# Row scales on ScalarE, x loaded ahead of w_in, casts moved, and the scan inputs multiplied in two halves

## The chip, the cores and the metric

The kernel runs on the eight cores of one Trainium2 chip. Each core takes one of the eight sequences of the batch (4096 tokens, 1024 features) and runs the whole layer on it; the cores exchange nothing. A core has five engines with instruction queues of their own: TensorE (PE) for matmuls and transposes, VectorE (DVE), ScalarE (ACT), GpSimd (POOL) and SyncE (SP), which issues most DMAs. An engine takes its instructions in program order and waits on semaphores. The metric is the device time in microseconds of the slowest core: a median of 2643.71 over three runs (2643.0 to 2647.42).

## The reference, cut to what matters

```
n = rms_norm(x, attn_norm_g)                    # x * rsqrt(mean(x*x) + eps) * g
proj = n @ w_in                                 # columns q, k, v, xr, gr (512 each)
xc = centred_depthwise_conv(xr)                 # 4 taps, over positions
for each direction (forward, backward):
    r, i = sigmoid(block_diag(xc)), sigmoid(block_diag(xc))
    a = exp(-8 * r * softplus(-lambda))
    u = sqrt(1 - a*a) * (i * xc)
    h[t] = a[t] * h[t-1] + u[t]                 # a scan; backward: from the end
y_lru = gelu(gr) * (h_fwd + h_bwd)
y_attn = differential attention of q, k, v with a relative bias
h = x + concat(y_attn, y_lru) @ w_out
out = rms_norm(h + swiglu(rms_norm(h)))
```

## The kernel before, in words

The program has a start, a front and a main loop, one behind the other. In the **start**, SP loads small constants and the first four tiles of x (128 rows each), POOL loads the X and G columns of w_in (casting f32 to bf16 on the way) and the block-diagonal weights wbd, and an all-engine barrier follows, ahead of which POOL drains its DMAs (line 1327 stands for the barrier). POOL then loads the K, Q and V columns.

The **front** takes the 4096 tokens in eight blocks of 512. A block of four row tiles passes four engines before its projection: ACT squares the rows of x with a running sum (`square`, line 455), POOL makes the inverse root (`rstd`, lines 680 and 683), DVE multiplies the rows by it into nb (`scale`, line 586), PE transposes nb (`turn`, line 398), and DVE copies the result to nT (`take_turned`, line 594). PE then projects 20 groups of eight matmuls (`project`, line 420): four of X, G, K, Q and V each, through four PSUM banks, so that a group waits for the eviction of the one four ahead of it. DVE evicts X and K, ACT evicts G, Q and V.

The recurrent part runs one and two blocks behind. In loop round b the X of block b-1 is convolved on DVE (`convolve`, lines 571 and 575), POOL casts it (line 690), PE multiplies it by the gates' weights (`gates`, lines 430 and 433, eight pairs p, two PSUM banks), ACT takes two tanh and an exp of each pair (lines 487, 492, 500), DVE makes the gated input IX (line 611), and POOL squares the decay into W (line 701). In round b+1 ACT takes the square root of W in place (line 478), DVE multiplies W by IX (`inputs_of_scan`, line 553), and scans the forward half (line 562); the backward half of W, called u, is stored to HBM and scanned in the main loop.

The order of each engine's work is written out by hand, in the loops of the functions below. DVE's order in a round: four X evictions, edges, the product of W and IX, then four times a scan, a convolution and (in the later three) a K eviction, with two scales among them; the last K eviction; then eight gated inputs, with the copies to nT and the other two scales among them. PE's order is the 20 projections with the gates behind the groups that `GATES_AFTER` names and the transposes behind those that `TURN_AFTER` names. ACT's order: square roots, G evictions, four squares, then the groups from 10 on with their evictions and gates. The tanh of line 492 writes one of two buffers, so that of pair p waits for the gated input of pair p-2. POOL's `cast_pieces` copies the weights of the later matmuls from f32 to bf16 in HBM by DMA, four pieces in each round, 46 in all; pieces 24 to 45 are w_down. SP stores the backward half of a, then u, then h, G, K, loads two tiles of x, stores Q, loads two more, stores V. POOL writes the backward rows of W only once the store of u of the block before has landed.

The **main loop** is a list of steps that a planner lays out before the program is built: one step is one tile of 128 keys for one unit of 512 queries and one head, 1024 steps, with output projection and feed-forward work packed between them by planned costs and due steps. Keys and values come in chunks of eight steps through three buffers; SP loads the first three chunks during the last rounds of the front, and the fourth once all stores of the front have landed and the first loads of the main loop have been issued. In the first 128 steps only attention runs. POOL casts the rest of w_down at steps 0, 32, 64 and 96; SP loads w_down at step 124.

Of the kernel before, what the change touches and what calls it, by code (L numbers as in the profile page):

```python
# [10 lines left out]
ALU = mybir.AluOpType  # L11
# [219 lines left out]
TURN_AFTER = {11: 0, 13: 1, 15: 2, 17: 3}  # L231
XR = 4
# [10 lines left out]
def pool_consts(k, pool):  # L243
    load_w_in(k, pool, ("X", "G"))
    pool.dma_start(out=k.wbd[:], in_=k.wbd_d).then_inc(k.d_wbd, 16)


def sp_consts(k, sp):
    sp.dma_start(out=k.prm[:], in_=k.prm_d).then_inc(k.d_prm, 16)
    sp.dma_start(out=k.lamv[:], in_=k.lamv_d).then_inc(k.d_prm, 16)  # L250
    sp.dma_start(out=k.ident[:], in_=k.ident_d).then_inc(k.d_prm, 16)
    for m in range(4):
        load_x_first(k, sp, m)
    sp.wait_ge(k.d_prm, 48)
# [195 lines left out]
def act_front(k, act):  # L450
# [51 lines left out]

    for m in range(4):
        square(m)
    for b in range(NB + 2):
        if b >= 2:
            roots(b - 2)
        for s in range(4):
            if b < NB:
                evict(b, 4 + s)  # L510
        for s in range(4):
            if b + 1 < NB:
                square(4 * (b + 1) + s)
        if b == 1:
            act_bias(k, act)
        for idx in range(10, GROUPS):
            if b < NB and idx >= 12:
                evict(b, idx)
            if 1 <= b <= NB and idx in GATES_AFTER:
                gates(b - 1, GATES_AFTER[idx])  # L520


def dve_front(k, dve):
# [26 lines left out]
    def inputs_of_scan(b):  # L550
        dve.wait_ge(k.s_root, 2 * (b + 1))
        dve.wait_ge(k.s_ix, 8 * (b + 1))
        dve.tensor_tensor(out=k.W[:], in0=k.W[:], in1=k.IX[:], op=ALU.mult).then_inc(k.s_u, 1)
        if b:
            dve.wait_ge(k.s_scan, NH * b)
            dve.wait_ge(k.d_hst, 16 * b)
            dve.tensor_copy(out=k.H[:, :, 0:1], in_=k.H[:, :, TB:TB + 1]).then_inc(k.s_carry, 1)
        dve.wait_ge(k.s_u, b + 1)
        dve.wait_ge(k.s_carry, b + 1)

# [19 lines left out]

    def scale(m):
        dve.wait_ge(k.d_xt[m % XR], 16 * (m // XR + 1))
        dve.wait_ge(k.s_rstd, m + 1)
        if m >= 2:
            dve.wait_ge(k.s_tr, m - 1)
        dve.tensor_scalar(out=k.nb[m % 2][:], in0=k.xt[m % XR][:], scalar1=k.stat[:, NT + m:NT + m + 1],  # L586
                          scalar2=None, op0=ALU.mult).then_inc(k.s_nb, 1)
# [16 lines left out]
    def gated_input(b, p):  # L604
# [4 lines left out]
        if b and p == 0:  # L609
            dve.wait_ge(k.s_u, b)  # L610
# [4 lines left out]
    for m in range(4):  # L615
        scale(m)
        if m:
            take_turned(m - 1)
    take_turned(3)
# [3 lines left out]
    for b in range(NB + 2):  # L623
# [13 lines left out]
        for c in range(4):  # L637
# [6 lines left out]
            if c >= 1 and b < NB:  # L644
                evict(b, 8 + c - 1)
                if b + 1 < NB and c >= 2:
                    scale(4 * (b + 1) + c - 2)
# [5 lines left out]
        for p in range(8):  # L653
            if 1 <= b <= NB:
                gated_input(b - 1, p)
            if b + 1 < NB and p % 2 == 1:
                take_turned(4 * (b + 1) + p // 2)
                if p < 5:
                    scale(4 * (b + 1) + 2 + p // 2)
# [15 lines left out]
def pool_front(k, pool):  # L675
# [34 lines left out]
    for b in range(NB + 1):  # L710
# [6 lines left out]
        if late:  # L717
            cast(b - 1, 1)
            cast_pieces(k, pool, 4 * (b - 1), 4 * (b - 1) + 2)
# [9 lines left out]
        if late:  # L729
            for p in range(2, 8):  # L730
                square_of_decay(b - 1, p)
            cast_pieces(k, pool, 4 * (b - 1) + 2, 4 * b)
# [496 lines left out]
def pool_main(k, pool):  # L1229
# [21 lines left out]
    for step in range(PLAN.steps):  # L1251
# [4 lines left out]
        if step % 32 == 0 and step < BSTEP:  # L1256
            pool.wait_ge(k.s_p, step + 1)
            cast_pieces(k, pool, 32 + 4 * (step // 32), 36 + 4 * (step // 32) if step < 96 else 24 + FC)


def build_nc():
# [5 lines left out]
    with es:  # L1267
# [35 lines left out]
        k.s_win = sem("weights_scaled")  # L1303
        k.s_fill, k.s_free, k.s_tanh, k.s_ss, k.s_rr = sem("filled"), sem("taken"), sem("tanh"), sem("sum_sq"), sem("rstd_h")
# [130 lines left out]
```

## Time and profile before

| what | value |
|---|---|
| median of three runs | 2643.71 us |
| the profiled execution | 2641.77 us, span of its slowest core 2640.7 us |
| spans of the eight cores | 2629.5 to 2640.7 us |
| PE, DVE, ACT, POOL busy in the span | 2362.7, 1307.7, 1477.6, 278.0 us |
| the front, from the first projection to the first scores | 50.1 to 490.9 us |
| DMA | 356.53 MB moved, mean 135 GB/s |

The busy times are of the slowest core. PE is busy for 89% of the span, but the ends of matmuls are modelled, and the mean runs over stages that differ. All times in the rows below count from the first instruction of that core.

### The profile page before, as it was taken

What the parts mean: (1) busy time and instruction counts of PE and PEld (TensorE: products, weight loads), DVE (VectorE), ACT (ScalarE), POOL (GpSimd) and SP (SyncE); (2) the same over time, 40 slices, a digit from 0 to 9 for tenths busy, and PEclk for the clock granted to TensorE, in tenths of its full rate; (3) what the DMA queues carried; (4) which work ended last, traced back from release to release, by engine and by line L of the source; (5) the groups of instructions that cost most, each with busy time, mean ns of one, the idle gap of its engine ahead of it and who ended that gap; (6) DMA issues with size and microseconds to landing.
All of it is one profiled execution on the core that took longest, in us unless ns stands there. A gap on an engine that the chain in (4) does not pass through costs nothing.

```text
span 2640.7 us, 48941 instructions; the slowest of 8 cores (2629.5 to 2640.7 us)
## 1 busy us (share of the span) xinstructions
PE 2362.7 (89%) x17030; PEld 1230.3 (47%) x17030; DVE 1307.7 (50%) x1803; ACT 1477.6 (56%) x1597; POOL 278.0 (11%) x416
## 2 busy tenths in 40 slices
PE   3988786468899989998999999999999999999898
PEld 1433332235455545554555555545554555555443
DVE  2567775433544354445444544554445443544443
ACT  1566565769556556655665566556655665566210
POOL 1333432200000010001000000100000000000100
PEclk9999898689899999999999999999998999999999
DMA  8367986755545344433553355245533552453152
GB/s 157 96 193 170 183 193 146 198 153 149 167 122 151 96 145 143 149 107 112 156 149 106 108 152 160 95 115 147 146 107 86 157 151 92 124 140 108 65 144 64
DMA packets 319900, 356.53 MB, mean 135 GB/s; under 512 B 15400, under 2 KB 241832, under 8 KB 318672
## 3 DMA queue, kind: packets, MB, share of 16 engines
q1 hardware_dynamic: 312512, 328.22, 43.2%
q0 software_dynamic: 7152, 25.17, 6.6%
q8 instruction: 147, 2.41, 0.4%
q14 instruction: 89, 0.73, 0.1%
HBM read 319.67 MB, written 78.23 MB: 151 GB/s over the span
## 4 chain that ended last, share of the span: by engine, by line
PE 76%; DVE 9%; issue 7%; ACT 4%; POOL 1%; SPq 1%; DMA 1%; DVEq 0%; ACTq 0%; POOLq 0%
PE ps_x L1015 25%; PE ps_o L967 16%; PE ps_x L1021 12%; PE ps_s L954 11%; PE ps_pj L420 6%; PE ps_x L1006 4%; ACT sb_PT L1054 2%; DVE sb_XC L575 2%; DVE sb_H L562 1%; DVE sb_PT L1138 1%; DVE sb_XC L571 1%; PE ps_x L1010 1%; ACT sb_P L1049 1%; DVE sb_kst L538 0%; PE ps_x L954 0%
## 5 line engine op out<-in xcount | busy, mean ns | idle before, releaser
L1054 ACT ACTIVATE sb_PT<-ps_s,sb_farb 128x1024 bf16<-128x1024 f32 x788 | 881.4, 1119 | 608.1 <-PE ps_s L954 607.7
L1015 PE MATMUL ps_x<-sb_n2T,sb_wr 128*128 128x512 bf16 x2816 | 706.8, 385 | 17.7 <-DVE sb_ga L1099 12.0
L967 PEld LDWEIGHTS ps_o<-sb_vr,sb_PT 128*128 128x128 bf16 x8192 | 548.0, 100 | 258.8 <-issue 66.4
L967 PE MATMUL ps_o<-sb_vr,sb_PT 128*128 128x129 bf16 x8192 | 652.6, 224 | 14.7 <-DVE sb_PT L1138 10.7
L954 PE MATMUL ps_s<-sb_qb,sb_kr 64*128 64x512 bf16 x1920 | 383.0, 394 | 73.6 <-ACT sb_PT L1054 40.9
L1015 PEld LDWEIGHTS ps_x<-sb_n2T,sb_wr 128*128 128x128 bf16 x2816 | 236.5, 98 | 352.5 <-issue 145.3
L1099 DVE SCALAR_TENSOR_TENSOR sb_ga<-sb_tg,ps_x 128x512 f32<-128x512 f32 x176 | 120.7, 686 | 465.3 <-ACT sb_tg L1062 465.2
L1021 PE MATMUL ps_x<-sb_wd,sb_actT 128*128 128x512 bf16 x1408 | 348.1, 381 | 0.0
L1138 DVE TENSOR_TENSOR sb_PT<-sb_P,sb_strip 128x1024 bf16<-128x1024 f32 x184 | 224.2, 1224 | 210.1 <-ACT sb_P L1049 109.3
L1049 ACT ACTIVATE sb_P<-ps_s 128x1024 f32<-128x1024 f32 x172 | 176.7, 1028 | 160.3 <-PE ps_s L954 152.7
L420 PE MATMUL ps_pj<-sb_nT,sb_win 128*128 128x512 bf16 x1024 | 241.1, 393 | 20.1 <-DVE sb_win L601 8.6
L1021 PEld LDWEIGHTS ps_x<-sb_wd,sb_actT 128*128 128x128 bf16 x1408 | 118.7, 97 | 163.4 <-issue 54.2
L954 PEld LDWEIGHTS ps_s<-sb_qb,sb_kr 64*128 64x128 bf16 x1920 | 95.9, 93 | 184.6 <-issue 98.1
L420 PEld LDWEIGHTS ps_pj<-sb_nT,sb_win 128*128 128x128 bf16 x1024 | 102.2, 101 | 148.6 <-issue 40.2
L1062 ACT ACTIVATE sb_tg<-ps_x 128x512 f32<-128x512 f32 x176 | 104.1, 592 | 112.6 <-PE ps_x L1015 112.6
L1105 DVE SCALAR_TENSOR_TENSOR sb_hblk<-ps_x,sb_hblk 128x512 f32<-128x512 f32 x64 | 44.1, 690 | 229.1 <-PE ps_x L1021 229.1
L1103 DVE TENSOR_TENSOR sb_actT<-sb_ga,ps_x 128x512 bf16<-128x512 f32 x176 | 120.4, 684 | 17.8 <-PE ps_x L1015 8.3
L1236 POOL TENSOR_SCALAR sb_rs<-sb_var 128x4 f32<-128x4 f32 x32 | 12.2, 383 | 1087.6 <-DVE sb_var L1166 1087.6
L1243 POOL TENSOR_SCALAR sb_rr<-sb_ss 128x1 f32<-128x1 f32 x64 | 17.3, 271 | 814.0 <-DVE sb_junkm L1110 814.0
L1089 DVE TENSOR_TENSOR sb_hblk<-sb_hblk,ps_x 128x512 f32<-128x512 f32 x64 | 43.9, 686 | 88.8 <-PE ps_x L1006 88.8
L398 PE MATMUL ps_ptr<-sb_ident,sb_nb 128*128 128x128 bf16 x256 | 23.1, 244 | 72.0 <-DVE sb_nb L586 72.0
L701 POOL TENSOR_TENSOR sb_W<-sb_A 128x512 f32<-128x512 f32 x64 | 74.5, 1165 | 78.2 <-ACT sb_A L500 76.8
(100 smaller groups left out, 1830.6 us busy)
## 6 DMA issues: line engine op xcount, KB each, us to landing
sb_wr<-w_gate_b SPq DMA_DIRECT2D x88, 512.0 KB, 4.7
sb_wr<-w_up_b SPq DMA_DIRECT2D x88, 512.0 KB, 6.0
sb_vr<-v_s SPq DMA_DIRECT2D x128, 260.0 KB, 4.0
sb_kr<-k_s SPq DMA_DIRECT2D x128, 256.0 KB, 3.2
sb_strip<-gvx_scr SPq DMA_DIRECT2D x32, 576.5 KB, 5.9
sb_xt<-x SPq DMA_DIRECT2D x32, 512.0 KB, 8.2
sb_hblk<-x SPq DMA_DIRECT2D x32, 512.0 KB, 5.1
sb_wr<-w_out_b SPq DMA_DIRECT2D x32, 512.0 KB, 4.8
```

The costliest lines, as they stand in the source:

```text
L420: m = pe.matmul(k.pj[n % 4][:], lhsT=lhs, rhs=rhs, start=(j == 0), stop=(j == DC - 1))
L954: m = pe.matmul(out[:, w, :], lhsT=kc[rows, cols], rhs=k.qb[u % 2][rows, :], start=True, stop=True)
L967: m = pe.matmul(out_region(k, r), lhsT=k.PT[g % NPT][:, w, s * P:(s + 1) * P], rhs=vc[:, kt % KT_CHUNK, 0:129], start=(kt == 0 and r % 3 = ...
L1006: m = pe.matmul(bank(k, g), lhsT=lhs, rhs=slot[:].rearrange("p (e n) -> p e n", e=4)[:, e % 4, :], start=(e == 0), stop=(e == DC - 1))
L1015: m = pe.matmul(bank(k, g), lhsT=slot[:].rearrange("p (j n) -> p j n", j=DC)[:, j, cols], rhs=k.n2T[:, j, :], start=(j == 0), stop=(j == D ...
L1021: m = pe.matmul(bank(k, g), lhsT=k.actT[:, f, g.a * P:(g.a + 1) * P], rhs=k.wd[:, f, g.b * TB:(g.b + 1) * TB], start=(f == 0), stop=(f == ...
L1049: act.activation(out=k.P32[n % 2][:], in_=src, func=AF.Exp).then_inc(k.s_p, 1)
L1054: act.activation(out=k.PT[g % NPT][:], in_=src, func=AF.Exp, bias=k.farb[:, h, side:side + 1]).then_inc(k.s_p, 1)
L1062: act.activation(out=k.tg[m % 2][:], in_=bank(k, g), func=AF.Tanh, scale=0.5).then_inc(k.s_tanh, 1)
L1099: dve.scalar_tensor_tensor(out=k.ga[:], in0=k.tg[m % 2][:], scalar=1.0, in1=bank(k, g), op0=ALU.add, op1=ALU.mult).then_inc(k.s_free, 1)
L1103: dve.tensor_tensor(out=k.actT[:, g.a, :], in0=k.ga[:], in1=bank(k, g), op=ALU.mult).then_inc(k.s_free, 1)
L1138: dve.tensor_tensor(out=k.PT[g % NPT][:], in0=k.P32[NEAR_BEFORE[g] % 2][:], in1=k.strip[u % 2][:, J:J - TB:-1].unsqueeze(1).to_broadcast([ ...
```

## The change

Row scales leave DVE for ACT: `scale` becomes an activation (a copy with a scale of its own for each row) in ACT's order, at the start behind the squares and later ahead of the gates of groups 10, 11, 14 and 16. The first x loads go ahead of the constants on SP, and POOL waits for them before it loads w_in. The product of W and IX is split: the forward half stays where it was, the backward half goes behind the convolutions, ahead of the last K eviction, with the store of u behind it. The last round of the front casts nothing; those four pieces of w_down and the rest are cast at steps 8, 24, 40, 56, 72 and 88 of the main loop, three at a time.

```diff
+SCALE_BEFORE = {10: 0, 11: 1, 14: 2, 16: 3}
 def pool_consts(k, pool):
+    for i in range(4):
+        pool.wait_ge(k.d_xt[i], 16)
     load_w_in(k, pool, ("X", "G"))
 def sp_consts(k, sp):
+    for m in range(4):
+        load_x_first(k, sp, m)
     sp.dma_start(out=k.prm[:], in_=k.prm_d).then_inc(k.d_prm, 16)
...
-    for m in range(4):
-        load_x_first(k, sp, m)
 # act_front
+    def scale(m):
+        act.wait_ge(k.s_rstd, m + 1)
+        if m >= 2:
+            act.wait_ge(k.s_tr, m - 1)
+        act.activation(out=k.nb[m % 2][:], in_=k.xt[m % XR][:], func=AF.Copy,
+                       scale=k.stat[:, NT + m:NT + m + 1]).then_inc(k.s_nb, 1)
     for m in range(4):
         square(m)
+        if m:
+            scale(m - 1)
+    scale(3)
...
+            if b + 1 < NB and idx in SCALE_BEFORE:
+                scale(4 * (b + 1) + SCALE_BEFORE[idx])
             if 1 <= b <= NB and idx in GATES_AFTER:
                 gates(b - 1, GATES_AFTER[idx])
 # dve_front: scale() and its calls are gone
-        dve.tensor_tensor(out=k.W[:], in0=k.W[:], in1=k.IX[:], op=ALU.mult).then_inc(k.s_u, 1)
+        dve.tensor_tensor(out=k.W[:, 0:NH, :], in0=k.W[:, 0:NH, :], in1=k.IX[:, 0:NH, :], op=ALU.mult).then_inc(k.s_uf, 1)
...
+    def inputs_of_backward(b):
+        dve.tensor_tensor(out=k.W[:, NH:2 * NH, :], in0=k.W[:, NH:2 * NH, :], in1=k.IX[:, NH:2 * NH, :],
+                          op=ALU.mult).then_inc(k.s_u, 1)
...
+        if b >= 2:
+            inputs_of_backward(b - 2)
         if b < NB:
             evict(b, 11)
 # pool_front
-            cast_pieces(k, pool, 4 * (b - 1), 4 * (b - 1) + 2)
+            cast_pieces(k, pool, 4 * (b - 1), 4 * (b - 1) + (2 if b < NB else 0))
...
-            cast_pieces(k, pool, 4 * (b - 1) + 2, 4 * b)
+            cast_pieces(k, pool, 4 * (b - 1) + 2, 4 * b if b < NB else 4 * (b - 1) + 2)
 # pool_main
-        if step % 32 == 0 and step < BSTEP:
+        if step % 16 == 8 and step < 8 * 15:
             pool.wait_ge(k.s_p, step + 1)
-            cast_pieces(k, pool, 32 + 4 * (step // 32), 36 + 4 * (step // 32) if step < 96 else 24 + FC)
+            cast_pieces(k, pool, 28 + 3 * (step // 16), min(31 + 3 * (step // 16), 24 + FC))
```

## Rows read from the trace of the kernel before

**Rows 1.** Page, part 4: the chain that ended last, by engine.

```profile
PE 76%; DVE 9%; issue 7%; ACT 4%; POOL 1%; SPq 1%; DMA 1%; DVEq 0%; ACTq 0%; POOLq 0%
```

**Rows 2.** Chain of waits: block starts (start us, us, engine, tile, line).

```profile
137.40 7.08 PE ps_pj L420 x32
...
295.01 7.08 PE ps_pj L420 x32
...
348.69 7.08 PE ps_pj L420 x32
...
400.67 7.08 PE ps_pj L420 x32
```

**Rows 3.** Timeline of a block: start us, us, engine, line, operation [idle before].

```profile
270.56 1.48 POOL L701 TENSOR_TENSOR sb_W<-sb_A 128x512 f32<-128x512 f32 x1
...
271.06 2.06 DVE L562 TENSOR_TENSOR_SCAN sb_H<-sb_A,sb_H,sb_W 128x512 f32<-128x512 f32 x1
...
271.39 1.01 PE L398 MATMUL ps_ptr<-sb_ident,sb_nb 128*128 128x128 bf16 x8 [6.62 <-DVE sb_nb L586]
...
272.20 3.31 PE L420 MATMUL ps_pj<-sb_nT,sb_win 128*128 128x512 bf16 x8
...
278.95 0.69 ACT L492 ACTIVATE sb_ti<-ps_pg,sb_cst 128x512 bf16<-128x512 f32 x1 [2.12 <-DVE sb_IX L611]
...
279.79 0.38 PE L433 MATMUL ps_pg<-sb_XCb,sb_wbd 128*128 128x512 bf16 x1 [1.91 <-ACT sb_ti L492]
...
286.83 0.59 ACT L472 CAST sb_vst<-ps_pj 128x512 bf16<-128x512 f32 x1 [1.30 <-PE ps_pj L420]
```

**Rows 4.** Groups by line, 0:420 us (count; busy us, mean ns; idle).

```profile
L586 DVE TENSOR_SCALAR sb_nb<-sb_xt,sb_stat 128x1024 bf16<-128x1024 f32 x32 | 27.1, 848 | 6.6 <-POOL sb_stat L683 6.6
...
L553 DVE TENSOR_TENSOR sb_W<-sb_W,sb_IX 128x4096 f32<-128x4096 f32 x6 | 26.6, 4426 | 0.0
...
L455 ACT ACTIVATE sb_junk<-sb_xt 128x1024 bf16<-128x1024 f32 x32 | 33.8, 1056 | 25.1 <-PEq L1327 22.6 <-ACT sb_junk L455 0.4
...
L701 POOL TENSOR_TENSOR sb_W<-sb_A 128x512 f32<-128x512 f32 x48 | 55.9, 1166 | 63.6 <-ACT sb_A L500 63.6
...
L398 PE MATMUL ps_ptr<-sb_ident,sb_nb 128*128 128x128 bf16 x256 | 23.1, 244 | 72.0 <-DVE sb_nb L586 72.0
```

**Rows 5.** Barrier's line: POOL's drain (ns min/median/max, start us).

```profile
L1327 POOLq DRAIN  x1: 27234/27234/27234, 3.3 to 3.3; - x1
```

**Rows 6.** Tile wbd: its load from issue to landing.

```profile
DMA to landing us min/median/max: 25.6/25.6/25.6
```

**Rows 7.** DMA queues, 0:60 us: packets, MB, share of 16 engines.

```profile
q0 software_dynamic: 5367, 5.72, 67.8%
q1 hardware_dynamic: 1680, 4.56, 24.0%
```

**Rows 8.** Timeline of the start, columns as in rows 3.

```profile
36.35 0.56 POOL L683 TENSOR_TENSOR sb_stat<-sb_stat,sb_mhalf 128x1 f32<-128x1 f32 x1
...
40.97 0.75 DVE L586 TENSOR_SCALAR sb_nb<-sb_xt,sb_stat 128x1024 bf16<-128x1024 f32 x1
```

**Rows 9.** Timeline of block 1, columns as in rows 3.

```profile
116.84 0.38 PE L430 MATMUL ps_pg<-sb_XCb,sb_wbd 128*128 128x512 bf16 x1 [1.42 <-ACT sb_tr L487]
```

**Rows 10.** Timeline of block 8, columns as in rows 3.

```profile
479.77 2.33 DVE L611 SCALAR_TENSOR_TENSOR sb_IX<-sb_ti,sb_XC 128x512 bf16<-128x512 bf16 x3
...
492.50 1.28 ACT L478 ACT_TABLE_LOAD   x1 [1.26 <-POOL sb_W L701]
```

**Rows 11.** Window 480:490: PE, PEld, DVE, ACT, POOL busy, clock, DMA share.

```profile
480.00:490.00 10.00, 5.24 (x9) 0.94 (x9) 5.63 (x7) 9.45 (x16) 7.35 (x7) 0.50 0.30 110
```

**Rows 12.** Tile u, 140:510 us: eight stores, issue to landing.

```profile
DMA to landing us min/median/max: 4.4/9.9/18.4
```

**Rows 13.** Chain of waits, 497:550 us: last store of h.

```profile
507.18 10.95 DMA h_s<-sb_H
```

**Rows 14.** Waits, 513:560 us (us in total, times, longest).

```profile
PE ps_s L954 <- DMA sb_vr<-v_s: 21.9, 1, 21.9
```

More of the change, by code:

```diff
@@ L557, in inputs_of_scan @@
             dve.tensor_copy(out=k.H[:, :, 0:1], in_=k.H[:, :, TB:TB + 1]).then_inc(k.s_carry, 1)
-        dve.wait_ge(k.s_u, b + 1)
+        dve.wait_ge(k.s_uf, b + 1)
         dve.wait_ge(k.s_carry, b + 1)
+    def inputs_of_backward(b):
+        dve.tensor_tensor(out=k.W[:, NH:2 * NH, :], in0=k.W[:, NH:2 * NH, :], in1=k.IX[:, NH:2 * NH, :],
+                          op=ALU.mult).then_inc(k.s_u, 1)
     def scan(b, c):
@@ L579, in convolve @@
         t.then_inc(k.s_xc, 1)
[L581 to L587, printed above, removed]
     def take_turned(m):
@@ L609, in gated_input @@
         if b and p == 0:
+            dve.wait_ge(k.s_uf, b)
             dve.wait_ge(k.s_u, b)
@@ L615, in dve_front @@
     for m in range(4):
[L616 to L619, printed above, removed]
+        take_turned(m)
     dve_bias(k, dve)
@@ L645, in dve_front @@
                 evict(b, 8 + c - 1)
-                if b + 1 < NB and c >= 2:
-                    scale(4 * (b + 1) + c - 2)
+        if b >= 2:
+            inputs_of_backward(b - 2)
         if b < NB:
@@ L657, in dve_front @@
                 take_turned(4 * (b + 1) + p // 2)
-                if p < 5:
-                    scale(4 * (b + 1) + 2 + p // 2)
 def cast_pieces(k, pool, first, last):
@@ L1303, in build_nc @@
         k.s_win = sem("weights_scaled")
+        k.s_uf = sem("scan_input_forward")
         k.s_fill, k.s_free, k.s_tanh, k.s_ss, k.s_rr = sem("filled"), sem("taken"), sem("tanh"), sem("sum_sq"), sem("rstd_h")
```

## The prediction, made before the changed kernel ran

> **What bounds the kernel now.** I read the page first, then the chain of waits, the groups by line, and the timeline of the front. The chain is mostly TensorE (PE) and hardly ScalarE (ACT) or VectorE (DVE) [rows 1], but that is a mean over two programs in a row: the front (projections, gates, scans) and the main loop. The change is in the front, so I read that alone. In its steady part a block of 512 tokens starts every 52.0 or 53.7 us: 295.01 to 348.69 is 53.68, 348.69 to 400.67 is 51.98, and from 137.40 to 400.67 there are five such periods, 263.3 us together, so three of the short kind and two of the long [rows 2]. Inside a block PE stops twice. The first stop is 6.62 us, ahead of the transposes, which wait for the scaled rows nb from DVE; the second is 1.91 us, where the gate matmul waits for ACT's tanh (line 492), which itself waited 2.12 us for DVE's gated input IX [rows 3]. The reader is to see that both stops have one owner: DVE runs without a gap from the last X eviction to the first IX (product into W, scans, convolutions, evictions, two scales), and IX comes last in that order. After each first stop the eight matmuls that follow take 3.31 us, where eight at full clock take 8 x 0.22 = 1.8: they run at 1.2 GHz instead of 2.4 [rows 2, 3]. In the group table the idle time ahead of the transposes, 72.0 us, is all put down to the scale: 33 of it are these stops in five blocks, the rest is the start [rows 3, 4].
>
> **The start.** A barrier ends when POOL's drain does: it begins at 3.3 and lasts 27.2 us, as the last of its loads (wbd) takes 25.6 us to land [rows 5, 6]. The squares stand behind the barrier, so an earlier x helps nothing by itself. Work of the DMA engines: in the first 60 us the software queue took 0.678 x 60 / 5.72 = 7.1 us per MB and the hardware queue 0.240 x 60 / 4.56 = 3.2 [rows 7]. Ahead of the barrier stand five software loads of 0.52 MB (18.6 us) and four x loads (6.6 us), 25.2 together. Now they start side by side; after the change POOL waits for x and the two go in series. If the engines are full the total stays and only a second start-up shows; if the overlap was free, all of x is added. Ends 0 and 6.6; I take 1.0, near the lower end, because 25.2 of work nearly fills the drain. The Trainium skill says (DMA: Bandwidth & Descriptors, Issuing engines are not separate DMA queues) that transfers from every issuing engine run on the same 16 engines and interleave; by that rule the order buys nothing and the sum would have 0 to 1 here, and the landing of wbd at the very end of the drain agrees.
>
> Behind the barrier, row scales were DVE's (0.75 alone, the fourth from 40.97 to 41.72); the first inverse root is ready at 36.35 + 0.56 = 36.91 [rows 8]. On ACT I price a scale like a square of the same shape, 1.06 [rows 4]; no row shows a scale there, the ends are 0.85 (DVE's mean) and 1.3. ACT's queue is square 0, 1, scale 0, square 2, scale 1, square 3, scale 2, scale 3: behind 36.91 stand six operations, 6.4 us, and about 0.3 of hand-overs (an estimate), so the last nb is there at 43.6 and not 41.72: **+1.9** (ends 1.0 and 3.5). The bias matmuls and all that follows on PE stand behind it, so nothing hides it.
>
> **Block 0** costs nothing: PE waits for the scaled weights there. **Block 1**: scale 0 goes ahead of the first gate tanh, for which PE already waits [rows 9], 1.0 whole. Scale 1 is mostly hidden behind PE's own matmuls, 0.2. Scales 2 and 3 add 2.0 to ACT's order in the second half, where it now idles 1.3 us for PE (the wait at 286.83 in a later block is the same one [rows 3]), so 0.7 and some 0.3 of hand-overs come through: **+2.2** (ends 0.9, the first alone, and 4.0, all four).
>
> **Five steady blocks.** DVE's way to IX loses two scales of 0.85 [rows 4] = 1.7 (the other two came behind IX). The product stays on that way: its forward half goes ahead of the scans, its backward half behind the convolutions but still ahead of the last K eviction and of IX. Two halves of 4.43 cost perhaps 0.1 more than the whole. The third gain: the fourth scan took 2.06 where POOL's square (270.56 to 272.04) stood across its start [rows 3]; DVE will come about 1 us earlier against POOL, so I credit 0.4 (ends 0 and 0.8). The Trainium skill has a rule for this (SBUF — State Buffer, SBUF: two separate sides): a DVE operation with two SBUF inputs and a GpSimd operation take a shared port pair by exclusive lock. By that rule the scan would be let in first and the credit is 0.8 or more, five times 0.4 off the sum; the row's excess agrees with a lock.
>
> So IX is 1.7 - 0.1 + 0.4 = 2.0 earlier. The wait of PE for nb goes, but what is late next is the tanh that waits for IX: PE arrives there some 5 us sooner and stops for about 6.5 us in one piece. Behind it ACT has two scales more (2.0) less its idle 1.3: 0.7 of the gain goes. 5 x (-2.0 + 0.7) = -6.5. Then the clock: a stop of 6.6 us was followed by matmuls at 1.2 GHz, and now that stop stands right ahead of the half of the block that sets its end. The long period is the one in which that half starts slow, at a price of 53.68 - 51.98 = 1.7 [rows 2]. I let all five be long: three more than now, +5.1. Together **-1.4**. Ends: -6.5 - 3.4 = -9.9 if all five are short; 5 x (-1.6 + 2.0) + 5.1 = +7.1 without the credit and with no slack on ACT.
>
> **Block 7** has no scales; the two halves of the product stand on the same way, **+0.1**. **Block 8**: the same, IX stays at 479.77 [rows 10]. But u is stored only behind the backward half, from about 479.8 on, and POOL's seven squares behind its first (1.17 each by the mean, 8.2 [rows 4]) write into W and wait for that store to land. POOL is done at 492.5 now (the table load follows it) [rows 10]. The store took 4.4 at its shortest, 9.9 in the median, 18.4 at its longest [rows 12]; ends 479.8 + 4.4 + 8.2 = 492.4, nothing, and with 18.4 506.4, +13.9. DMA engines are 0.30 busy from 480 to 490 [rows 11] and two casts are gone from this block, so I stay near the short end, 5.3: **+0.8**. In steady blocks the same store starts at 33 of 52 us, and the squares end with the last decay anyway: nothing up to a landing of 12.
>
> **The last stores.** PE waits 21.9 us in the main loop for a load that SP issues behind all the stores of the front [rows 14]; the last, of h, is issued at 507.18 and takes 10.95 to land [rows 13]. So what counts is that landing, and an ACT that enters the main loop sooner or later is hidden under 21.9 us. Now u is stored four scans ahead of h; after, both megabytes leave together some 0.5 later. Alone 2 x 4.4 = 8.8 [rows 12], so 1.6 sooner; on top of each other 10.95 + 4.4, so 5 later. Six casts are gone from just ahead and three come at the main loop's step 8, beside these stores: no sure sign. I take **+0.9**. The moved casts of w_down end at step 88, far ahead of their use at step 124.
>
> **The sum.** 1.0 + 1.9 + 2.2 - 1.4 + 0.1 + 0.8 + 0.9 = +5.5 on the profiled execution's 2641.77 (span 2640.7), so 2647.3. That execution is 1.9 below the median of the runs shown, 2643.71; against the median it is 2649.2. Its own range is 2644 to 2655.
>
> **Rivals.**
> (a) The wait for nb was the real bound and nothing takes its place: PE gets 6.62 back in each of five blocks. The rest of the sum is +6.9, ACT's share +3.5: 6.9 + 3.5 - 33.1 = -22.7, 2621. For it speaks that the 72.0 us all name the scale; against it that the second stop comes from IX at the end of the same gapless DVE order. It decides from where IX is 3.1 us earlier per block (15.5 / 5) instead of 2.0. Chance 0.12, all of it faster.
> (b) PE comes out of its one stop at 2.4 GHz: -9.9 for the blocks, 2640.7. For: three of five second halves do so now. Against: they come out of 1.91 us, not 6.6. Chance 0.12 (0.03 of it faster).
> (c) The late store of u holds POOL: at a landing of 15 us the tail pays 479.8 + 15 + 8.2 - 492.5 = 10.5 instead of 0.8, 2658.9; it decides from some 5 us in block 8 and 12 in steady blocks. Against: the idle DMA engines [rows 11]. Chance 0.12.
> (d) ACT's scales are hidden in the start and in block 1: 5.5 - 4.1 = +1.4, 2645.1. Against: ACT's order, in which PE waits for the end of it both times [rows 8, 9]. Chance 0.09.
>
> **Numbers.** The forecast keeps 0.55. 0.2%, or 5.3 us, is about what a measurement of this kernel can tell from no change; 0.33 of the forecast lies above that, 0.22 below. Slower 0.33 + 0.12 = 0.45; same 0.22 + 0.09 + 0.09 = 0.40; faster 0.15. Leaving out (a) and the far end of (c) and the bounds, the range is 2639 to 2661.
>
> **What would show it.** After: PE's transposes without a wait for nb, and one stop of 6 to 7 us at line 433 <- ACT's tanh <- DVE's IX, followed by matmuls at about 0.4 us; periods near 52.5; the first projection 2 to 4 us later; block 1 some 2 us longer; POOL's second square waiting for the store of u; h landing about when it does. Wrong, if the stop at line 433 is under 3 us, if the periods fall below 50, or if POOL's wait runs into the square roots.

## The result, and the profile after

The changed kernel takes 2662.46 us in the median of five runs (2662.25 the fastest) against 2644.68 of the kernel before beside it: a ratio of 1.0062 with a 95% interval of 1.0047 to 1.0076, so slower by some 16 us. The forecast was 2649.2 (2639 to 2661): the direction held, the size was three times too small. Runs in which half of the chip's cores had a lower clock are left out of all ratios here; of one experiment (e5) too few were left for a ratio. The profiled execution took 2662.41, with a span of 2661.4.

Stages are read from single executions, on the profiled core and as medians over the eight cores. A block's period goes from its first X eviction to the next block's; "last round" goes from the first X eviction of block 7 to the 25th exponential of the main loop, the one behind TensorE's wait of 21.9 us [rows 14].

| stage, us | forecast | profiled cores | median of 8 cores |
|---|---|---|---|
| barrier (start of the first square) | +1.0 | 30.84 to 34.26, +3.4 | 29.8 to 33.0, +3.3 |
| first square to first projection | +1.9 | 19.27 to 21.15, +1.9 | 22.9 to 24.8, +1.9 (to its eviction) |
| block 0 | 0 | 42.49 to 48.42, +5.9 | 42.6 to 45.0, +2.4 |
| block 1 | +2.2 | 43.43 to 46.38, +3.0 | 43.4 to 46.4, +2.9 |
| five steady blocks | -1.4 | 263.3 to 267.9, +4.7 | 259.9 to 267.9, +8.0 |
| last round | +1.8 (0.1 + 0.8 + 0.9) | 143.1 to 153.7, +10.6 | 143.8 to 151.0, +7.2 |
| behind it | 0 | 2094.9 to 2085.8, -9.0 | 2088.5 to 2089.1, +0.7 |

The column of the profiled cores adds up to 20.5, against 20.6 between the two profiled executions. The medians add up to 26.4, more than the 16 to 18 of the runs: medians of stages need not add up, and the slowest core alone sets the time. The last row of the profiled cores is no gain of the change: the kernel before has cores at 2082.8 there, the changed kernel at 2091.6. Block 0 depends on the core more than on the kernel: before the change two cores took 47.7 and six 42.5 to 42.9; after it, cores lie from 43.5 to 48.4.

The page of the changed kernel, the chain by engine (it answers rows 1) and one group of part 5:

```profile
PE 77%; DVE 7%; issue 6%; ACT 5%; DMA 1%; POOL 1%; SPq 1%; DVEq 0%; ACTq 0%; POOLq 0%
...
L708 POOL TENSOR_TENSOR sb_W<-sb_A 128x512 f32<-128x512 f32 x64 | 75.4, 1193 | 108.4 <-DMA u_s<-sb_W 67.3
```

DVE has lost two points in the chain. POOL's squares, whose idle time was put down to ACT before [rows 4], now wait 67.3 us for the store of u: the wait that the change adds is there and large. POOL's share of the chain is 1% before and after, so these waits are hardly on the path.

The start (answers rows 5 and 8). First the DMA line of 0 to 60 us in 40 slices of 1.5 us, before and after:

```profile
DMA  0459999999999999993000599999999999999999
```

```profile
DMA  0589599302969999999995003999999999999999
```

Then POOL's loads and drain, and ScalarE's scales, in the changed kernel:

```profile
11.88 3.20 POOL L240 DMA_DIRECT2D sb_win<-w_in  x4 [11.19 <-DMA sb_xt<-x]
```

```profile
L1335 POOLq DRAIN  x1: 20345/20345/20345, 13.6 to 13.6; - x1
```

```profile
40.42 1.15 ACT L510 ACTIVATE sb_nb<-sb_xt,sb_stat 128x1024 bf16<-128x1024 f32 x1 [3.77 <-POOL sb_stat L690]
...
45.88 1.15 ACT L510 ACTIVATE sb_nb<-sb_xt,sb_stat 128x1024 bf16<-128x1024 f32 x1 [0.15 <-POOL sb_stat L690]
```

In the line of after, three slices (10.5 to 15 us) stand at 3, 0 and 2: x has landed, and the first packets of w_in are still to come. Before, the engines are full from slice 3 on until 27 us, some 3.5 us ahead of the drain's end. Three slices that are some eight tenths empty make 1.5 x (0.7 + 1.0 + 0.8) = 3.8 us; that is the size of the 3.4. The hole differs from core to core: core 0 has three slices at 0.8, 0.1 and 0.4 there (2.6 us), and its first square starts 2.4 us later. Of each pair of neighbouring cores one starts its first square at 31.0 to 32.0 and the other at 34.1 to 34.5, where the eight lay between 29.1 and 30.8 before; no run here shows why. The Trainium skill's rule (DMA: Bandwidth & Descriptors, Issuing engines are not separate DMA queues) speaks of transfers that interleave; here the wait takes the interleaving away, and the measurement decides.

A steady block (answers rows 3), the timeline from 281 to 299 us:

```profile
283.65 1.30 DVE L581 TENSOR_TENSOR_SCAN sb_H<-sb_A,sb_H,sb_W 128x512 f32<-128x512 f32 x1
...
283.83 1.95 POOL L708 TENSOR_TENSOR sb_W<-sb_A 128x512 f32<-128x512 f32 x1
...
284.87 1.19 DVE L590 TENSOR_SCALAR sb_XC<-sb_XT,sb_prm 128x512 f32<-128x512 f32 x1
...
289.15 2.37 DVE L577 TENSOR_TENSOR sb_W<-sb_W,sb_IX 128x2048 f32<-128x2048 f32 x1
...
293.65 0.59 PE L436 MATMUL ps_pg<-sb_XCb,sb_wbd 128*128 128x512 bf16 x1 [6.92 <-ACT sb_ti L495]
...
294.88 3.62 PE L423 MATMUL ps_pj<-sb_nT,sb_win 128*128 128x512 bf16 x8
...
298.60 0.60 ACT L471 ACTIVATE sb_qst<-ps_pj 128x512 bf16<-128x512 f32 x1 [2.04 <-PE ps_pj L423]
```

TensorE's two stops of 6.62 and 1.91 [rows 3] have become one of 6.92, as forecast. Behind it eight matmuls take 3.62, half the clock, and now ScalarE, which is to evict them, waits 2.04 for them. So the half clock sits in the stretch that sets the block's end. In the kernel before, the matmuls at half clock came behind the first stop, while VectorE was still on its way to the gated input; TensorE stopped for another 1.91 behind them, so they cost nothing.

The end of the front (answers rows 10, 13 and 14): chain of waits, POOL's squares and casts, TensorE's wait.

```profile
529.89 17.48 DMA h_s<-sb_H
```

```profile
506.12 8.36 POOL L708 TENSOR_TENSOR sb_W<-sb_A 128x512 f32<-128x512 f32 x7 [6.07 <-DMA u_s<-sb_W]
532.23 1.51 POOL L679 DMA_DIRECT2D w_down_b<-w_down  x3 [17.75 <-ACT sb_PT L1061]
```

```profile
PE ps_s L961 <- DMA sb_vr<-v_s: 28.8, 1, 28.8
```

The last store of h takes 17.48 instead of 10.95, and TensorE waits 28.8 instead of 21.9 behind it. Three casts are issued 2.3 us after that store.

### The profile page after: what moved, and what is told of

It reads as the page before. It is cut to its first block, busy times and chain, and to the rows that moved or that the text cites. A ratio compares the mean times of both kernels' runs of the same rounds, so it can differ in the third digit from the quotient of the medians.

```text
span 2661.4 us, 48931 instructions; the slowest of 8 cores (2650.1 to 2661.4 us)
## 1 busy us (share of the span) xinstructions
PE 2357.9 (89%) x17030; PEld 1224.7 (46%) x17030; DVE 1278.8 (48%) x1779; ACT 1510.3 (57%) x1629; POOL 276.9 (10%) x416
## 4 chain that ended last, share of the span: by engine, by line
PE 77%; DVE 7%; issue 6%; ACT 5%; DMA 1%; POOL 1%; SPq 1%; DVEq 0%; ACTq 0%; POOLq 0%
PE ps_x L1022 24%; PE ps_o L974 15%; PE ps_x L1028 12%; PE ps_s L961 11%; PE ps_pj L423 8%; PE ps_x L1013 4%; ACT sb_PT L1061 2%; DVE sb_XC L594 1%; DVE sb_PT L1145 1%; DVE sb_H L581 1%; DVE sb_W L577 1%; DMA h_s<-sb_H 1%; ACT sb_ti L495 1%; ACT sb_P L1056 1%; ACT sb_tr L490 1%
## 5 line engine op out<-in xcount | busy, mean ns | idle before, releaser
L623 DVE SCALAR_TENSOR_TENSOR sb_IX<-sb_ti,sb_XC 128x512 bf16<-128x512 bf16 x64 | 46.3, 732 | 89.4 <-ACT sb_ti L495 89.2
L708 POOL TENSOR_TENSOR sb_W<-sb_A 128x512 f32<-128x512 f32 x64 | 75.4, 1193 | 108.4 <-DMA u_s<-sb_W 67.3
L1096 DVE TENSOR_TENSOR sb_hblk<-sb_hblk,ps_x 128x512 f32<-128x512 f32 x64 | 43.9, 686 | 87.8 <-PE ps_x L1013 87.8
```

## The experiments

All with the profile's stages as medians over eight cores, in us; the ratio is against the kernel before, beside which each ran. One profile stands for each kernel, so differences below some 2 us in block 0, 1 or the five blocks are not read.

| kernel | first square | to first eviction | block 0 | block 1 | five blocks | last round | ratio [95%] |
|---|---|---|---|---|---|---|---|
| before | 29.8 | 22.9 | 42.6 | 43.4 | 259.9 | 143.8 | 1 |
| after | 33.0 | 24.8 | 45.0 | 46.4 | 267.9 | 151.0 | 1.0062 [1.0047, 1.0076] |
| e1 x first | 33.4 | 22.9 | 45.1 | 44.3 | 261.5 | 145.1 | 0.9988 [0.9961, 1.0015] |
| e2 scales | 30.2 | 24.8 | 43.6 | 46.3 | 270.6 | 143.4 | 1.0048 [1.0015, 1.0080] |
| e3 split | 30.1 | 22.9 | 43.8 | 44.3 | 262.4 | 144.0 | 0.9995 [0.9967, 1.0024] |
| e4 casts | 30.1 | 22.9 | 43.8 | 44.3 | 261.9 | 145.4 | 0.9960 [0.9930, 0.9990] |
| e5 two scales | 30.0 | 23.1 | 46.2 | 45.9 | 264.8 | 147.6 | none |
| e6 two, late | 30.1 | 22.9 | 43.3 | 48.7 | 257.9 | 146.0 | 1.0012 [0.9999, 1.0025] |
| e7 after, casts later | 33.1 | 24.8 | 45.9 | 46.3 | 267.9 | 145.1 | 1.0045 [1.0032, 1.0058] |
| e8 after, whole product | 33.8 | 24.8 | 46.0 | 46.3 | 270.4 | 144.4 | 1.0059 [1.0044, 1.0073] |
| e9 after, filled stop | 33.4 | 24.8 | 44.7 | 52.1 | 258.1 | 145.1 | 1.0080 [1.0049, 1.0112] |
| e10 after, projection ahead | 33.3 | 24.8 | 46.0 | 47.3 | 260.4 | 148.4 | 1.0055 [1.0030, 1.0080] |
| e11 candidate 1 | 29.8 | 23.1 | 43.8 | 47.3 | 260.6 | 139.2 | 0.9995 [0.9985, 1.0005] |
| e12 candidate 2 | 29.9 | 22.9 | 46.3 | 44.3 | 258.5 | 138.7 | 0.9956 [0.9944, 0.9969] |
| e13 casts later | 29.8 | 23.0 | 42.7 | 44.3 | 261.5 | 138.5 | 0.9988 [0.9957, 1.0019] |
| e14 split, casts | 29.6 | 22.9 | 45.1 | 44.3 | 262.4 | 148.6 | 1.0026 [1.0004, 1.0047] |
| e15 split, casts later | 29.8 | 22.9 | 44.6 | 44.3 | 263.7 | 142.9 | 0.9991 [0.9967, 1.0014] |

**Each part alone (e1 to e4).** Each is the kernel before with the lines of one part of the diff above: the start's two functions; the scales; the two halves of the product; the casts. They ask which part carries the loss. My theory was that ScalarE's scales do, the rival that the split does.

> The kernel before with one part alone: x loaded in front of the parameters and of w_in, SP first, with POOL's wait for the four tiles. Theory A (the start adds up): the first square starts 3.4 us later, as in the changed kernel's trace (34.26 against 30.84 on the profiled cores), all of it is carried to the end of the front, and the time is 2.0 to 3.5 us above the kernel before. Rival (the start is not carried): the later barrier only shifts waits, for instance the three waits of VectorE for w_in in block 0 (8.6 us in all), and the time moves by less than 1 us; block 0 would then be 2 to 3 us shorter.

> The kernel before with one part alone: the 32 row scales on ScalarE. Theory A (ScalarE carries the loss): start +1.9 us, block 1 +2, each of the five steady blocks +0.9 to +1.6 (the sum that the changed kernel's trace shows for both parts), so +8 to +12 us. Rival 1 (the split carries it): start +1.9 and block 1 +2 only, the steady blocks are unmoved or shorter, +1 to +4 us. Rival 2 (the two only lose together): below +2 us.

> The kernel before with one part alone: the product W*IX in two halves, the backward half behind the convolutions. Theory A: the gated inputs start some 1.3 us earlier per steady block, so the five blocks lose 0 to 6 us; the stores behind the last backward half end 6 to 7 us later than before; the sum is -1 to +7 us, and h_s of the last round lands 17 us after its issue instead of 11. Rival (the split carries the loss of the steady blocks): they are 0.9 to 1.6 us longer each, and the time is +11 to +15 us.

> The kernel before with one part alone: no cast transfers in the last front block, the same pieces given out in the main loop. Theory A: the stores of the last rounds share the 16 DMA engines with less, the store of u lands earlier and the main part's first exponential starts 0 to 3 us earlier: -3 to 0 us. Rival (the casts cost more in the main loop): the pieces issued there delay the weight tiles or take POOL's turn; +1 to +4 us.

The scales alone are slower by 0.48%, 13 us, and their stages say where: +1.9 in the start, +2.9 in block 1, and 54.1 us a steady block against 52.0. The split alone leaves the steady blocks where they were within what a profile tells (262.4), and the first gated input too: 32.84 after the block's first X eviction against 32.78. In e2 it comes at 31.30. So the 1.3 us by which it comes earlier in the changed kernel (31.47) are all the scales', which left VectorE. The barrier of e1 ends 3.6 us later, as in the changed kernel, and no later stage takes it back; its ratio is too wide to show 3 us. The ratio of e4, 10 us below, is more than its stages show (its last round is no shorter), and stays unplaced. No part alone lengthens the last round by more than 2 us against the kernel before, where the changed kernel loses 7.2.

**Which scales, and where (e5, e6).** The kernel before with two of four scales per block on ScalarE. In e5 they stand ahead of the first and second gate as in the change, in e6 both behind the second:

```
+SCALE_BEFORE = {10: (0,), 11: (1,)}     # e6: SCALE_AFTER = {11: (0, 1)}
...
+            if b + 1 < NB and idx in SCALE_BEFORE:
+                for m in SCALE_BEFORE[idx]:
+                    scale(4 * (b + 1) + m)
...
-                if b + 1 < NB and c >= 2:
-                    scale(4 * (b + 1) + c - 2)
```

> The kernel before, with only the first two row scales of each following block on ScalarE, at the places that the change gives them; the other two and the four of the start stay on VectorE. Theory A (what a scale costs is its place: ScalarE waits 6 us ahead of the first gated input and is the bound behind it): the first gated input comes 1.3 to 1.5 us earlier as in the run with all scales moved, and the stretch behind it stays at 19.2 us, so a steady block takes 50.5 us and the time is 6 to 9 us below the kernel before. Theory B (TensorE's stop in one piece costs what it costs there too): the stretch behind grows by 1.3 us to 20.5, which is what the run with all scales moved has left after its two scales; the block stays at 51.9 and the time within 2 us. Rival (any scale on ScalarE costs its 1.14 us): 53 us a block, +6 us.

> As the run before this one, but both scales stand behind the second gate on ScalarE, so that TensorE's stop stays in two pieces as in the kernel before. Theory A: as there, 50.5 us a block, 6 to 9 us below the kernel before. Theory B (the stop in one piece costs): 50.5 to 51 us a block here against 51.9 there; the difference between the two runs is 4 to 7 us.

Theory B holds, with a higher price than it gave. In both runs the first gated input comes at 31.3. Behind it e5 takes 21.7 us (20.5 were expected), with no scale of ScalarE in that stretch, where the kernel before takes 19.2: a steady block of 53.0. That is also the number of the rival by which any scale costs its time; e6, with the same two scales and 51.6 a block, speaks against it. One window over the last third of a steady block (columns: busy time of PE, PEld, DVE, ACT, POOL; granted clock; DMA share), first before, then after, e5 and e6:

```profile
276.16:297.14 20.98, 17.66 (x99) 8.45 (x98) 12.24 (x17) 16.76 (x28) 9.36 (x10) 1.00 0.91 254
```

```profile
291.45:314.68 23.23, 18.93 (x91) 8.77 (x92) 8.62 (x15) 18.28 (x28) 8.64 (x9) 0.84 0.96 257
```

```profile
283.66:304.93 21.27, 17.34 (x89) 8.58 (x92) 11.01 (x15) 16.29 (x26) 8.28 (x9) 0.87 0.95 252
```

```profile
283.59:303.35 19.76, 15.95 (x91) 7.83 (x92) 11.00 (x15) 16.17 (x26) 8.25 (x9) 1.00 0.94 246
```

The granted clock goes with the way in which TensorE stops: 0.84 and 0.87 with one long stop just ahead, 1.00 with two (in e6 from the third steady block on, 0.92 in the first two). In the block of e6 the two are:

```profile
276.51 0.61 PE L399 MATMUL ps_ptr<-sb_ident,sb_nb 128*128 128x128 bf16 x8 [4.31 <-ACT sb_nb L508]
...
286.00 0.38 PE L434 MATMUL ps_pg<-sb_XCb,sb_wbd 128*128 128x512 bf16 x1 [3.09 <-ACT sb_ti L493]
```

At that clock the last three steady blocks of e6 take 50.9 us on five of its eight cores. But e6 pays 5.3 us in block 1, which I did not expect and have not traced, and is no faster as a whole.

**The stop filled (e9, e10).** Two versions of the changed kernel. e9 puts 28 matmuls that nobody reads into the stop; e10 puts the projection of index 14 ahead of the fourth gate, so that real work falls into it:

```
+        if p == 3 and b + 1 < NB:
+            pe.wait_ge(k.s_eva, evictions(GROUPS * (b + 1) + 12, ACT_KINDS))
+            for _ in range(FILL):
+                pe.matmul(k.pj[(GROUPS * (b + 1) + 12) % 4][:], lhsT=k.ident[:], rhs=k.nT[(b + 1) % 2][:, 0, :], start=True, stop=True)
```

```
+            held = b >= 1 and 13 <= idx <= AHEAD
+            for i in (idx,) if not held else range(13, AHEAD + 1) if idx == AHEAD else ():
...
```

> The changed kernel with 28 matmuls without a reader (into a bank that the next projection but three overwrites; about 6.0 us at full clock) on TensorE in the stop of 6.92 us ahead of the fourth gate. Theory A (the stop in one piece halves the clock of the stretch that sets the block's end): the last stretch shows a granted clock of 1.00 instead of 0.83 to 0.89 and a steady block takes 51.3 to 52.2 us instead of 53.6; 7 to 11 us below the changed kernel, about the kernel before plus 6 to 9. Rival (ScalarE's two scales and its order are the bound behind the stop): the clock rises and the block stays within 0.4 us of 53.6. Rival 2 (the filler is granted half the clock itself): it takes 12 us and the blocks are 4 to 6 us longer.

> The changed kernel with the projection of index 14 put ahead of the fourth gate on TensorE, so that 1.7 us of the stop of 6.92 us is filled with work that stood behind it. Theory A (TensorE is the bound from the stop to the end of the block): 1.7 us a steady block for the projection, and up to 1 more where the shorter stop leaves more of the clock: 51 to 52 us a block, 8 to 13 us below the changed kernel. Rival (ScalarE is the bound there, with two scales and six gates): 0 to 0.6 us a block.

The timeline of TensorE in a block of e9, and its last third:

```profile
280.28 6.21 PE L438 MATMUL ps_pj<-sb_nT,sb_ident 128*128 128x512 bf16 x28
287.38 0.38 PE L441 MATMUL ps_pg<-sb_XCb,sb_wbd 128*128 128x512 bf16 x1 [0.89 <-ACT sb_ti L500]
...
288.05 1.89 PE L424 MATMUL ps_pj<-sb_nT,sb_win 128*128 128x512 bf16 x8
```

```profile
285.18:305.85 20.67, 17.70 (x98) 8.08 (x96) 8.34 (x15) 18.13 (x28) 8.67 (x9) 1.00 0.98 270
```

The eight matmuls take 1.89 instead of 3.62, the clock is 1.00, and a steady block 51.6 instead of 53.6, with nothing else changed in it. That is the price of the one long stop: 2.0 us a block, shown by taking it away. The rest adds up: the gated input comes 1.3 earlier and, at full clock, the stretch behind it takes 51.6 - 31.5 = 20.1 against 19.2, which I put down to ScalarE's two scales less what they find free. That is argued and not shown by itself: e6, whose two scales stand ahead of the gated input, has 50.9 - 31.3 = 19.6 there at full clock, so the two later scales account for some 0.5 of the 0.9, and the rest is open. e10 gains 1.5 a block, just short of the 1.7 to 2.7 expected and well above the 0 to 0.6 of the rival: that speaks for TensorE as the bound there. Neither gets its gain into the whole time. e9 pays 5.7 in block 1, which has no such stop to fill: TensorE's longest wait there is 2.46 us in the changed kernel, and the filler takes 6.2. And in both profiles the slowest core had one late block, 64.2 us in e9 (65.1 on another core) and 58.0 in e10. ScalarE waited there for x, which took 29 us to land (10 to 12 on a neighbour in e10), and some 8 us for a store of a. That does not come with the shorter blocks: e3, e4, e14 and e15, whose steady blocks are no shorter than before by more than 0.2, each have a late block of 55.3 to 60.2 us on one or two cores (in the one of e4, ScalarE waits 5.5 us for x and 11.1 for the store of a). The single profiles of the kernel before and of the changed kernel have none.

**The last round (e7, e8, e14, e15, e13).** e7 is the changed kernel, e13 the casts' part alone, and e15 the casts and the split, all with the main loop's cast pieces one turn later; e8 is the changed kernel with the whole product, e14 the casts and the split as changed.

```
-        if step % 16 == 8 and step < 8 * 15:
+        if step % 16 == 8 and 24 <= step < 8 * 17:
...
-            cast_pieces(k, pool, 28 + 3 * (step // 16), min(31 + 3 * (step // 16), 24 + FC))
+            cast_pieces(k, pool, 25 + 3 * (step // 16), min(28 + 3 * (step // 16), 24 + FC))
```

> The changed kernel with the cast pieces of the main part one turn later (first at step 24 instead of 8). Theory A (the last stores are late because store u, store h and the three pieces of step 8 come within 3 us of each other): h_s of the last round lands 9 to 11 us after its issue instead of 14 to 17, and the 25th exponential of the main part starts 46 to 49 us after the first instead of 53; the time is 4 to 7 us below the changed kernel. Rival (the two stores alone hold each other up): h_s still lands 14 us or more after its issue, and nothing is won.

> The changed kernel with the product W*IX in one piece again, all else kept. Theory A (the split gives back 0.55 us a steady block when ScalarE is the bound, and costs 4 to 6 us at the last stores together with the casts): steady blocks 54.1 us each against 53.6, the 25th exponential 47 to 49 us after the first instead of 53, the two cancel and the time is within 3 us of the changed kernel. Rival (the split is neutral in the last round): 2 to 4 us above the changed kernel.

> The kernel before with one part of the change, mended: no casts in the last front block, the first pieces of the main part at step 24 instead of 8. Theory A (the casts' part is worth its price once no piece meets the stores): from the last round's first eviction to the 25th exponential of the main part 138 to 140 us instead of 146.8, the rest as before: 6 to 9 us below the kernel before. Rival (the candidate's gain was the projection ahead): 0 to 3 us below.

> The kernel before with two parts: the split product and no casts in the last front block with the main part's pieces from step 8, as changed. Theory A (the two only lose together, by the late store of u and the pieces of step 8): h_s of the last round lands 13 to 17 us after its issue, the 25th exponential of the main part starts 51 to 55 us after the first against 47 in the kernel before; about +3 us in all. Rival (the later start or the scales are needed for it): 47 to 49 us, and the time 2 to 5 us below the kernel before.

> As the run before this one, with the main part's pieces from step 24. Theory A: the 25th exponential 42 to 47 us after the first, the time 2 to 7 us below the kernel before and 0 to 5 us above the run with the casts alone, which is what the 5 us later store of u costs. Rival (the split is what costs): within 2 us of the kernel before.

The chains of e14, e7 and e13 at the last store of h:

```profile
512.95 17.67 DMA h_s<-sb_H
```

```profile
526.57 8.31 DMA h_s<-sb_H
```

```profile
505.02 4.50 DMA h_s<-sb_H
```

Against the kernel before, split and casts together are enough (e14): 17.67 (13.6 in the median of the cores), and a last round 4.7 longer, with neither the scales nor the start. Its ratio is 7 us above the kernel before, where about 3 were expected; with the 13 of the scales (e2) that makes 20 against the 16 of the whole change, and the intervals allow for the difference. Either alone stays within 2 us of the kernel before (e3, e4). With the casts out of the way by one turn the changed kernel gets 5.9 of its 7.2 back (e7), and with the whole product 6.6 (e8). The split lets u leave only 0.6 us ahead of h instead of 5, and the casts of step 8 are issued onto both.

But this is not one collision that needs both parts, for the kernel before pays a price of its own there: without casts near the stores, e13 has a last round of 138.5, 5.3 shorter. Measured from e13, the split alone costs 4.4 (e15, the price that its expectation gave to the later store of u), the casts of step 8 alone 6.9 (e4), and both together 10.1 (e14). The last store of h takes 4.6, 8.6, 7.0 and 13.6 us in the medians of e13, e15, e4 and e14. Each part costs by itself once the baseline is free of casts; only beside the old casts does the split cost nothing (e3, 144.0 against 143.8). What the change saved by taking the casts out of the last block hides part of both prices.

e8 shows why the split is worth nothing here: its steady blocks take 270.4 against 267.9, so the split gives back 2.5 us when ScalarE's scales are there, and takes 6.6 at the end. In time e8 is within 1 us of the changed kernel. e7 is 4.5 us below the changed kernel by the two ratios, as expected, though their intervals overlap. Of e15 the time, 2 us below the kernel before, sits at the near edge of what theory A gave it, and by its interval may as well be no change. The time of e13, 3 us below with an interval from 11 below to 5 above, does not show the 6 to 9 that were expected; its last round, 138.5 where 138 to 140 were expected, does.

**Candidates (e11, e12).** Both are the kernel before with the casts' part as in e13; e11 has the two scales of e5 and the projections of indices 14 and 15 ahead of the fourth gate, e12 only that of index 14.

> A candidate: the kernel before, with no casts in the last front block (the first cast pieces of the main part at step 24), only the first two scales of a block on ScalarE, and the projections of indices 14 and 15 ahead of the fourth gate. Theory A (TensorE is the bound behind the stop): the first gated input at 31.3, and 3.4 us of work are moved into the stop: 48 to 50 us a steady block against 52.0, and 10 to 20 us below the kernel before. Rival (ScalarE is next, 16.3 us of work in 21.7): 50.5 us, 5 to 8 us below. It fails (not below the kernel before) if the second projection's eviction holds TensorE past the first gated input.

> A candidate: the kernel before, with no casts in the last front block (first pieces of the main part at step 24) and the projection of index 14 ahead of the fourth gate; scales, product and start as before. Theory A: the projection (1.7 us) falls into the stop of 1.9 us that TensorE has there: 50.3 to 51 us a steady block instead of 52.0, 5 to 10 us below the kernel before. Rival (the 1.9 us stop becomes a later wait for ScalarE or VectorE): 51.6 to 52 us a block and 0 to 3 us below.

e11 misses: 52.1 a steady block, not 48 to 50, and block 1 is 3.9 longer; it ends where the kernel before is. What holds its blocks up was not traced. e12 is faster than both kernels, 0.9956 or 12 us below the kernel before. Its last round is 5.2 shorter, and that is the casts' (e13 has 5.3). Its steady blocks are 51.7 on every core, where the kernel before has 52.0 with some at 53.7; the projection moved ahead, 1.7 us of work, brings 0.3, as the rival said: a later wait takes its place. Last round and steady blocks are 6.6 of the 12; its stages place no more. The stop of 1.91 is gone, and TensorE waits for ScalarE's next tanh instead:

```profile
275.14 1.01 PE L399 MATMUL ps_ptr<-sb_ident,sb_nb 128*128 128x128 bf16 x8 [6.62 <-DVE sb_nb L589]
...
285.30 0.38 PE L431 MATMUL ps_pg<-sb_XCb,sb_wbd 128*128 128x512 bf16 x1 [0.59 <-ACT sb_tr L490]
```

## Why the prediction was wrong in its size

**Barrier, +1.0 against +3.4.** The step "25.2 of work nearly fills the drain" was right as a sum of work, but its conclusion that only a second start-up shows was priced far too low. The full overlap of before is lost once: the engines run dry between x and w_in. e1 has 3.6 by itself.

**Start, +1.9.** Right: a scale on ScalarE takes 1.14, not 1.06, but the hand-overs priced at 0.3 hardly show; six operations behind the first inverse root take 6.6, where 6.7 were forecast.

**Block 0, 0 against +2.4 in the median.** Its fastest cores go from 42.5 to 43.5, in e2 as well, so about 1 us is the scales'; I had put none. The rest is a clock level that some cores have in either kernel: over block 0 the granted clock is 0.89 to 0.96 on cores that take 46.2 to 48.4 us, and 1.00 on cores that take 42.5 to 43.9.

**Block 1, +2.2 against +2.9.** Right in kind. Its first two scales carry nearly all (e5: 45.9 with two, 46.3 with four), where I had given them 1.2. Up to 0.9 of it is not the scales': the kernel before has cores at 43.4 and at 44.3 there, and e1, e3 and e4, which move no scale, have 44.3 in the median.

**Steady blocks, -1.4 against +4.7, or +8.0 in the median.** With the last stores this step failed most. The -1.4 is for a core with two long blocks; for the median core, which had none, the same terms give 5 x (-1.3 + 1.7) = +2.0, so the miss is 6 us either way. Per block, forecast and measured: the gated input 2.0 earlier against 1.3; ScalarE's part 0.7 against 0.9; the clock 1.7 in blocks that had been at full clock, against 2.0. With -1.3 + 0.9 + 2.0 = +1.6 a block comes 8.0. The mechanism of the clock, that the long stop stands ahead of the critical half, was right; e9 shows it with 1.89 against 3.62 for eight matmuls. The Trainium skill describes a like pattern (TensorE: Matmul & The Clock Gate, HAM oscillation — how this bites in real kernels), bursts of matmuls that each start at the lower clock behind a wait for a DMA; the trace agrees, with a wait for ScalarE in its place. The term that was mis-sized most is the gated input: I had credited 0.4 for the fourth scan, because POOL's square would no longer stand across its start. The scan did fall to 1.30. But now the square takes 1.95 and the convolution's first operation behind the scan 1.19 instead of 0.52; the delay moved to the neighbour, and a wait of 0.46 in the third convolution came on top. From start to start, 0.8 is won at the scan and 1.0 lost behind it and in the third convolution, so the credit of 0.4 became a loss of some 0.3. By the Trainium skill's rule of the shared pair (SBUF — State Buffer, SBUF: two separate sides), which I had let argue for a larger credit, whoever starts first blocks the other; the rows fit a lock, and say nothing for a gain.

**Block 8, +0.8 against +2.1 on the profiled core, nothing in the median.** The +2.1 counts from block 8's first gated input, which is itself 0.9 later there. POOL waits 6.07 for the store of u, which landed in 6.3 on this core and in 4.5 to 4.9 on the others; my 5.3 lies between. But the forecast took POOL as free there before, and on six of the eight cores it was not: it waited 1.5 to 7.3 us for the earlier store of u, and only 1.5 on the profiled core. In the median over the cores ScalarE's table load behind these squares comes 91.7 us after block 7's first X eviction before and 91.5 after. Rival (c) is refused: the store landed far below 15 us, and 67.3 us of such waits in seven rounds left POOL's share of the chain at 1%.

**Last stores, +0.9 against +7.2 (the whole last round, forecast +1.8).** The step that failed is the overlap of these transfers. I saw both halves of it, "on top of each other ... 5 later" and "three come at the main loop's step 8, beside these stores", and took them for "no sure sign". Each was a price: 4.4 for the two stores that leave together (e15 against e13) and 6.9 for the casts of step 8 (e4 against e13), less the 5.3 that the casts had cost in their old place.

Rival (a) fell, since the long stop came in place of the short ones; (b) fell, since TensorE came out of it at 1.2 GHz; (d) fell with the start and block 1 as forecast.

## What to carry to other kernels

Before moving work to an idle engine, mark where in the period that engine waits and where it sets the end: here two scales of 1.14 us ahead of the gated input are hidden in ScalarE's waits, and two behind it leave an estimated 0.5 to 0.9 us a block. Joining two stops of TensorE into one ahead of the critical half costs clock as well as order; look at the granted clock of that half by itself, and fill the stop with real work or leave it in two. A store that is made later is to be checked against everything that another queue issues within its landing time, not against its own cover alone. And test the parts of a change also from a version that has none of their prices: against the kernel before, the split and the casts looked harmless alone, because that kernel was paying for its casts at the same place.

## What was not expected of the hardware

28 matmuls without a reader, 6.21 us of otherwise idle TensorE, kept the granted clock of the following stretch at 1.00 instead of 0.84. Where a VectorE scan started ahead of POOL's square instead of behind it, the scan fell from 2.06 to 1.30 us, but the operation behind it went from 0.52 to 1.19 and POOL's square from 1.48 to 1.95. Where two stores of a megabyte and three casts were issued within 4 us of each other, the last store took 17.5 us (14.4 in the median of the cores); with 5 us between the stores and no cast beside them it takes 4.50 (4.6).
